# A hybrid attention and state-space block on eight cores: the conv blocks' silu moves from a tanh on ScalarE and a product on VectorE to one Silu on ScalarE

## The chip, the cores and the metric

One Trainium2 chip, all eight of its cores. Each core takes half of the sequence of one of four batch rows (1024 tokens) and needs no other core. The metric is the device time of one execution in microseconds, of the slowest core. Engines are called PE (TensorE), ACT (ScalarE), DVE (VectorE), POOL (GpSimd) and SP (SyncE), as in the profile.

## The reference, cut to what matters

One decoder layer. After an RMSNorm, one input projection gives q, k, v, z, xBC, dt and two gates. A sliding-window attention branch and a Mamba-2 branch are computed, gated and merged, and an output projection, a SwiGLU FFN and a per-layer embedding gate follow. The change lies at the head of the Mamba-2 branch:

```python
def causal_depthwise_conv(x, w, bias):
    out = lax.conv_general_dilated(
        x, w[:, None, :], window_strides=(1,), padding=[(CONV_WIDTH - 1, 0)],
        dimension_numbers=('NWC', 'WIO', 'NWC'), feature_group_count=x.shape[-1])
    return out + bias
...
        xbc = jax.nn.silu(causal_depthwise_conv(xbc, conv_w[i], conv_b[i])).astype(f32)
        xs, bm, cm = jnp.split(xbc, [D_INNER, D_INNER + SSM_GROUPS * D_STATE], axis=-1)
```

The conv has four taps per channel and 3072 channels, 24 blocks of 128. The kernel uses silu(c) = (c/2)(1 + tanh(c/2)).

## The kernel before, in words

Channels lie on partitions and a core's 1024 tokens along the free dimension. Weights (bf16) come in chunks of 256 columns (1 MB) through a ring of four buffers, which POOL fills. The stages are: norm and attention projections (to about 200 us); the **conv stage** with the attention work woven in (about 200 to 650 us); a barrier of all engines; the chunked scan (to about 840 us); then the gates, the output projection, the FFN and the embedding gate.

In the early stages the order of the work is a list TICKS that every engine walks in the same order. A tick is one projection of PE, 16 matmuls of 128x512 (`early_proj`, line 584). 32 ticks make q, k, v and dt; then come 88 **conv ticks**, here numbered 0 to 87: conv block n (44 in all: 20 of the previous half's tokens, "p", and 24 of this core's, "m") has the ticks 2n and 2n + 1, one for each half of its tokens. The result waits in one of three PSUM banks (`pacc`). Of a conv block:

- ACT copies each half out of PSUM (`evac`, L1052), at the odd tick also makes the first tap over the whole 128x1024 block (`first_tap`, L1058), and then the tanh of the block before (`tanh_half`, L1065).
- DVE adds the other three taps (`taps`, L1366), and then multiplies (1 + tanh) by the conv result of the block before, to bf16 (`silu`, L1386). At the start DVE halves the conv weights in the constants, so that the taps give c/2. (The bias is halved with them: 120 columns, the weights' 96 and the bias's 24.)
- POOL copies the three columns of history in front of the block (L1771) and saves the last three of a "p" block (L1775). Three buffers `pre` and three `cacc` (NB = 3) go round; `silu(n)` gives a pair of them free, for `evac` and for POOL.

Woven between them, by ticks:

- Scores of 32 attention units, each at the conv tick 1 + (13n)//5 of PE (`scores`, L669 and L671) into `pair`, which is two PSUM banks in one buffer, so that scores(n + 1) waits until the exponentials of n have read it. DVE takes the maxima at that tick (L1395); ACT takes four exponentials and one small one at the next tick (`exps`, L1074, L1076), as the last but one thing it does there. Units are 2 or 3 ticks apart. Three ticks after the scores come the transposes (PE L681, ACT copies L1083), after five the values (PE L693, DVE L1409 to L1411), and after every fourth unit a turn of the outputs (PE L701, ACT L1088).
- The state of the previous half, at the ticks 15 to 30, 33 to 40 and 43 to 50: PE transposes (L650, L651), DVE scales and copies (L1551, L1553), PE multiplies (L658) one tick later.
- dt of this half at the ticks 54 to 58 (an Exp and a Ln on ACT, L1092 and L1094; one more Exp at 57), and the split exponents at the ticks 60, 63, 66 and 69 (DVE L1427 to L1434, ACT L1108, L1109).

ACT walks an odd tick in this order: `evac`, `first_tap`, `tanh_half` of the block before, then `exps` if it is their tick, then the copies. Each engine works strictly in order, so that a wait holds up all that stands behind it. Transposes and values share two PSUM banks (`paux`). Before an activation whose function isn't in the table that ScalarE has loaded, the compiler puts an ACT_TABLE_LOAD, which bears the line of that activation.

Of the kernel before, what the change touches and what calls it, by code (L numbers as in the profile page):

```python
# [147 lines left out]
def build(NT):  # L148
# [33 lines left out]
    with st:  # L182
# [6 lines left out]
        def sem(name):  # L189
            return st.enter_context(nc.semaphore(name))  # L190
# [202 lines left out]
        s_halo = sem("conv_halo_saved")  # L393
        s_tap = sem("conv_first_tap")
        s_conv = sem("conv_taps")
        s_th = sem("conv_tanh")
        s_silu = sem("conv_silu")
        s_arep = sem("exponent_a_by_row")
        s_spl = sem("exponent_split")
# [134 lines left out]
        with nc.Block() as block:  # L534
# [3 lines left out]
            def _(e):  # L538
# [243 lines left out]
                        ins = e.transpose(out=bk[:, i * 128:(i + 1) * 128], in_=vg[n % 2][:, i * 128:(i + 1) * 128], identity=identb)  # L782
                    ins.then_inc(s_vt, 1)

                e.wait_ge(s_cstb, 10)
                for i in range(2):
                    for j in range(4):
                        norm_sum(i, j)
# [218 lines left out]
            def _(e):  # L1007
# [38 lines left out]
                def evac(n, tg):  # L1046

                    key = ("x", n, tg)
                    e.wait_ge(s_pacc, pacc.filled(key))
                    if n >= NB and tg == 0:  # L1050
                        e.wait_ge(s_silu, n - NB + 1)
                    e.activation(out=pre[n % NB][:, 3 + tg * MW:3 + (tg + 1) * MW], in_=pacc.bank(key)[:, 0:MW], func=AF.Copy).then_inc(s_pacc_act, 1)  # L1052

                def first_tap(n):
# [2 lines left out]
                    e.wait_ge(s_pacc_act, pacc.freed(("x", n, NG - 1)))  # L1057
                    e.activation(out=cacc[n % NB], in_=pre[n % NB][:, 0:TK], func=AF.Identity, scale=C("convw", blk * 4, blk * 4 + 1), bias=C("convb", blk, blk + 1)).then_inc(s_tap, 1)  # L1058

                def tanh_half(n):  # L1060

                    e.wait_ge(s_conv, n + 1)
                    if n < NPB:
                        e.wait_ge(s_halo, n + 1)
                    e.activation(out=pre[n % NB][:, 3:3 + TK], in_=cacc[n % NB], func=AF.Tanh).then_inc(s_th, 1)  # L1065

                def exps(n):

# [83 lines left out]
                for t in range(NTK):  # L1152
                    what, a, b = TICKS[t]
                    for i in range(2, NJ):
                        if NORM_AT[i] in (t, t - 1):
                            squares(i, 2 * (t - NORM_AT[i]))
                            squares(i, 2 * (t - NORM_AT[i]) + 1)
                        if t == NORM_AT[i] + (2 if i < 4 else 3):
                            norm_root(i)
                    if what in ("q", "k"):  # L1160
                        rope_copy((what, a, b), MW)
                    elif what == "kp":
                        rope_copy((what, a, b), 128)
                    elif what == "v":
                        vcopy((what, a, b), a + 1)
                    elif what == "vp":
                        vcopy((what, a, b), 0)
                    elif what == "x":
                        tag, blk = CONVB[a]
                        if blk >= 20 and b == 0:  # L1170
                            key = ("h", blk)
                            e.wait_ge(s_pacc, pacc.filled(key))
                            e.activation(out=halo[:, blk, 0:3], in_=pacc.bank(key)[:, 1:4], func=AF.Copy).then_inc(s_pacc_act, 1)
                        evac(a, b)
                        if b == NG - 1:
                            first_tap(a)
                            if a >= 1:
                                tanh_half(a - 1)
                    if t == DTP:
                        dt_soft("p", dtv_p[:, 4, :, :], dtv_p[:, 0, :, :], 0, 0)  # L1180
                    if t == DTP + 2:
                        dt_sums("p", dtv_p)
                    if t == DTP + 3:
                        e.wait_ge(s_dt1, 3)
                        e.activation(out=dtv_p[:, 4, :, :], in_=dtv_p[:, 4, :, :], func=AF.Exp).then_inc(s_dt2, 1)
                    if t == DTM:
                        dt_soft("m", dtv_m[:, 7, :, :], dtv_m[:, 0, :, :], 4, 4)
                    if t == DTM + 2:
                        dt_sums("m", dtv_m)
                    if t == DTM + 3:  # L1190
                        e.wait_ge(s_dt1, 4 + 3)
                        e.activation(out=dtv_m[:, 4, :, :], in_=dtv_m[:, 7, :, :], func=AF.Exp).then_inc(s_dt2, 1)
                        e.activation(out=dtv_m[:, 5, :, :], in_=dtv_m[:, 3, :, :], func=AF.Exp).then_inc(s_dt2, 1)
                        e.activation(out=dtv_m[:, 2, :, :], in_=dtv_m[:, 2, :, :], func=AF.Exp).then_inc(s_dt2, 1)
                    if t in LR_TICK:
                        exponent_rows(LR_TICK[t])
                    if t - 1 in SC_TICK:
                        exps(SC_TICK[t - 1])
                    if t in PT_TICK:
                        probs_copy(PT_TICK[t])  # L1200
                    if t in AT_TICK:
                        outputs_copy(AT_TICK[t])
                    if t >= 2 and S1_TICK.get(t - 2, (0, 0))[1] == NT - 1:
                        g = S1_TICK[t - 2][0]
                        e.wait_ge(s_st_dve, g + 1)
                        e.activation(out=Sbf[:, g, :], in_=S32[:, g, :], func=AF.Copy).then_inc(s_sb, 1)
                tanh_half(NCB - 1)
                barrier(e, "act", 1)

                z_tanh(0)  # L1210
# [93 lines left out]
            def _(e):  # L1304
# [64 lines left out]
                        else:  # L1369
                            ins.then_inc(s_conv, 1)  # L1370

                def silu(n):

                    tag, blk = CONVB[n]
                    if tag == "p":
                        dst = XBX_p[blk // 4 % 2][:, blk % 4, :] if blk < 16 else XBB_p[:, blk % 2, :]
                    else:
                        dst = XBX[:, blk, :] if blk < 16 else XBB[:, blk - 16, :]
                    e.wait_ge(s_th, n + 1)
                    if tag == "p" and blk >= 18:  # L1380
                        e.wait_ge(s_paux, paux.filled(("s1", (blk - 18) * NT + NT - 1)))
                    elif tag == "p" and 8 <= blk < 16:
                        e.wait_ge(s_paux, paux.filled(("s1", (blk // 4 - 2) * NT + NT - 1)))
                    elif tag == "m" and 8 <= blk < 16:
                        e.wait_ge(s_paux, paux.filled(("s1", 4 * NT - 1)))
                    e.scalar_tensor_tensor(out=dst, in0=pre[n % NB][:, 3:3 + TK], scalar=1.0, in1=cacc[n % NB], op0=ALU.add, op1=ALU.mult).then_inc(s_silu, 1)  # L1386

                def maxima(n):

                    a_ = ast[n % 2]  # L1390
# [89 lines left out]
                for dst, src in ((identb, CS("ident")), (rotmb, CS("rotm")), (quadb, C("quad")), (dhi, C("dcol")), (maskb[0], CS("amask")), (maskb[1], CS("amask0"))):  # L1480
                    e.tensor_copy(out=dst, in_=src).then_inc(s_cstb, 1)
                e.tensor_scalar(out=nsink, in0=C("sinks"), scalar1=-1.0, scalar2=None, op0=ALU.mult).then_inc(s_cstb, 1)
                o = CST["convw"][0]
                e.tensor_scalar(out=cst[:, o:o + 120], in0=cst[:, o:o + 120], scalar1=0.5, scalar2=None, op0=ALU.mult).then_inc(s_cstb, 1)
                e.wait_ge(s_cstb, 4)
                e.tensor_tensor(out=dlo, in0=C("dcol"), in1=dhi, op=ALU.subtract).then_inc(s_cstb, 1)
                e.wait_ge(s_aexp, 1)
# [7 lines left out]
                for t in range(NTK):  # L1495
# [65 lines left out]
                        maxima(SC_TICK[t])  # L1561
                    if what == "x" and b == NG - 1:
                        taps(a)
                        if a >= 1:
                            silu(a - 1)
                silu(NCB - 1)
                barrier(e, "dve", 1)
                z_silu(0)
                by_token(0)
# [446 lines left out]
```

## Time and profile before

| | us |
|---|---|
| median of 3 runs (lowest, highest) | 2428.74 (2427.42, 2846.66) |
| the profiled execution's own time | 2428.59 |
| its span, on core 5, the slowest | 2427.0 |
| the span on the other cores | 2413.7 to 2426.7 |
| PE busy of the span | 2294.4 (95%) |
| DVE busy | 1096.7 (45%) |
| ACT busy | 638.4 (26%) |
| POOL busy | 639.4 (26%) |

The profiled execution took 2428.59 us, of which 2427.0 lie between the first and the last instruction of core 5. Shares over the span hide the stages: DVE's 45% are 75% in the conv stage and a third of the time later.

### The profile page before, as it was taken

To read this page: it belongs to the slowest core of one execution; us is meant where nothing else is said; L and a number is where in the kernel's file an instruction comes from. 1 tells how busy PE (TensorE), PEld (TensorE's weight loads), DVE (VectorE), ACT (ScalarE), POOL (GpSimd) and SP (SyncE) were. 2 spreads that over 40 slices of the span, in tenths; PEclk is the share of its full clock that TensorE was granted. 3 is DMA by queue.
4 is the path that set the end of the run, shared out by engine and by line. 5 is a ranking of instruction groups with operands and counts; after the bars stand their busy time and mean duration, and the time that the engine had idled before them with its cause. 6 is when DMAs were issued, how large, how long until landed. Compare 5 with 4: busy or idle time off the path is not lost.

```text
span 2427.0 us, 33857 instructions; the slowest of 8 cores (2413.7 to 2427.0 us)
## 1 busy us (share of the span) xinstructions
PE 2294.4 (95%) x12050; PEld 1094.5 (45%) x12050; DVE 1096.7 (45%) x1659; ACT 638.4 (26%) x1074; POOL 639.4 (26%) x681
## 2 busy tenths in 40 slices
PE   5979999999899999999999999999999999999995
PEld 3435444444455544444444444444444444444442
DVE  4685777677799711211133341322322322325546
ACT  3324545556577711010111100000000000002332
POOL 0450000010288711111124212012022021125565
PEclk8989999999899999999999999999999999999997
DMA  9324304132312243444475264334444334363403
GB/s 237 126 72 74 66 12 79 36 70 53 61 41 41 47 94 70 79 78 80 77 165 124 51 122 84 73 70 76 81 73 84 70 70 87 70 116 59 87 18 122
DMA packets 34180, 193.72 MB, mean 80 GB/s; under 512 B 4064, under 2 KB 6496, under 8 KB 15072
## 3 DMA queue, kind: packets, MB, share of 16 engines
q0 software_dynamic: 23360, 154.94, 35.1%
q1 hardware_dynamic: 10656, 36.61, 4.6%
q8 instruction: 101, 1.65, 0.3%
q14 instruction: 63, 0.52, 0.1%
HBM read 336.89 MB, written 8.39 MB: 142 GB/s over the span
## 4 chain that ended last, share of the span: by engine, by line
PE 84%; DVE 9%; issue 3%; ACT 2%; POOL 1%; DMA 0%; DVEq 0%; SPq 0%; ACTq 0%; POOLq 0%
PE pb L576 49%; PE pb L938 12%; PE pb L584 11%; PE pb L742 4%; DVE arena L1343 2%; PE pb L631 1%; DVE arena L1366 1%; DVE arena L1619 1%; PE pair L671 1%; DVE arena L1458 1%; PE pair L669 1%; PE pb L622 1%; DVE arena L1386 1%; DMA arena<-xq 0%; PE pb L681 0%
## 5 line engine op out<-in xcount | busy, mean ns | idle before, releaser
L576 PE MATMUL pb<-arena 128*128 128x512 bf16 x5632 | 1224.6, 379 | 7.5 <-ACT arena L1291 3.9
L576 PEld LDWEIGHTS pb<-arena 128*128 128x128 bf16 x5632 | 551.1, 98 | 675.3 <-issue 14.7
L584 PE MATMUL pb<-arena 128*128 128x512 bf16 (+1 forms) x1760 | 407.9, 388 | 19.6 <-DVE arena L1343 13.3
L938 PE MATMUL pb<-arena 128*128 128x512 bf16 x1408 | 305.2, 379 | 7.9 <-DVE arena L1651 6.7
L584 PEld LDWEIGHTS pb<-arena 128*128 128x128 bf16 x1760 | 171.0, 100 | 221.9 <-issue 46.5
L1276 ACT ACTIVATE arena<-pb 128x512 f32<-128x512 f32 x88 | 52.2, 597 | 785.5 <-DVE pb L1630 785.5
L1611 DVE TENSOR_TENSOR arena<-pb,arena 128x512 f32<-128x512 f32 x224 | 154.8, 691 | 224.9 <-PE pb L938 151.9
L938 PEld LDWEIGHTS pb<-arena 128*128 128x128 bf16 x1408 | 137.3, 98 | 175.9 <-issue 11.7
L1630 DVE TENSOR_TENSOR pb<-pb,arena 128x512 f32<-128x512 f32 x120 | 83.7, 699 | 265.2 <-PE pb L576 264.7
L1366 DVE SCALAR_TENSOR_TENSOR arena<-arena 128x1024 f32<-128x1024 f32 x132 | 169.6, 1285 | 41.5 <-ACT arena L1058 31.4
L1875 POOL TENSOR_TENSOR arena<-arena 128x512 f32<-128x512 f32 x88 | 111.0, 1263 | 235.2 <-ACT arena L1276 235.2
L1651 DVE TENSOR_TENSOR arena<-pb,arena 128x512 bf16<-128x512 f32 x88 | 60.9, 692 | 245.3 <-PE pb L576 241.5
L1858 POOL TENSOR_TENSOR arena<-arena 128x512 f32<-128x512 f32 x90 | 114.8, 1275 | 81.4 <-ACT arena L1256 80.3
L1240 ACT ACTIVATE arena<-pb 128x512 f32<-128x512 f32 x64 | 38.2, 597 | 327.3 <-PE pb L576 327.3
L742 PE MATMUL pb<-arena 128*128 128x512 bf16 x512 | 118.3, 385 | 0.5 <-issue 0.5
L1256 ACT ACTIVATE arena<-arena 128x512 f32<-128x512 f32 x96 | 60.3, 628 | 164.7 <-DVE arena L1611 162.0
L1602 DVE TENSOR_TENSOR arena<-pb,arena 128x512 f32<-128x512 f32 x32 | 22.1, 691 | 179.8 <-PE pb L576 179.8
L1686 POOL DMA_DIRECT2D arena<-w_in x52 | 28.6, 551 | 244.1 <-PE pb L584 118.9
L1052 ACT ACTIVATE arena<-pb 128x512 f32<-128x512 f32 x88 | 52.5, 600 | 153.4 <-PE pb L584 153.4
L1595 DVE TENSOR_TENSOR arena<-pb,arena 128x512 f32<-128x512 f32 x32 | 22.1, 691 | 133.5 <-PE pb L576 133.5
L742 PEld LDWEIGHTS pb<-arena 128*128 128x128 bf16 x512 | 49.0, 99 | 55.8 <-issue 4.3
L1686 POOL DMA_DIRECT2D arena<-w_up x22 | 11.7, 532 | 227.4 <-PE pb L938 119.0
(205 smaller groups left out, 2079.9 us busy)
## 6 DMA issues: line engine op xcount, KB each, us to landing
arena<-w_in POOLq DMA_DIRECT2D x52, 1024.0 KB, 8.7
arena<-w_gate POOLq DMA_DIRECT2D x22, 1024.0 KB, 8.9
arena<-w_up POOLq DMA_DIRECT2D x22, 1024.0 KB, 8.3
arena<-w_down POOLq DMA_DIRECT2D x20, 1024.0 KB, 8.5
arena<-xq SPq DMA_DIRECT2D x4, 2048.0 KB, 15.5
arena<-xpq SPq DMA_DIRECT2D x4, 2048.0 KB, 9.8
arena<-w_ssd_br POOLq DMA_DIRECT2D x8, 1024.0 KB, 8.2
arena<-w_o POOLq DMA_DIRECT2D x8, 1024.0 KB, 12.7
```

What stands on the lines that cost most here:

```text
L576: ins = e.matmul(out=bk[:, 0:MW], lhsT=wb[:, k, cb * 128:(cb + 1) * 128], rhs=src[:, k, tg * MW:(tg + 1) * MW], start=(k == 0), stop=(k == ...
L584: ins = e.matmul(out=bk[:, 0:b - a], lhsT=wb[:, k, cb * 128:(cb + 1) * 128], rhs=src[:, k, a:b], start=(k == 0), stop=(k == KC - 1))
L742: ins = e.matmul(out=bk, lhsT=UT[:, k, cs], rhs=w[:, k], start=(k == 0), stop=(k == KC - 1))
L938: ins = e.matmul(out=bk[:, 0:MW], lhsT=wdn[cp][0][:, k, cb * 128:(cb + 1) * 128], rhs=ACTT[:, ring + k, tg * MW:(tg + 1) * MW], start=(k = ...
L1052: e.activation(out=pre[n % NB][:, 3 + tg * MW:3 + (tg + 1) * MW], in_=pacc.bank(key)[:, 0:MW], func=AF.Copy).then_inc(s_pacc_act, 1)
L1256: e.activation(out=sq[i % 2], in_=H[:, m, tg * MW:(tg + 1) * MW], func=AF.Square, scale=D ** -0.5).then_inc(s_hq, 1)
L1366: ins = e.scalar_tensor_tensor(out=cacc[s], in0=pre[s][:, j:j + TK], scalar=C("convw", blk * 4 + j, blk * 4 + j + 1), in1=cacc[s], op0=ALU ...
L1611: e.tensor_tensor(out=hv, in0=acc.bank(key)[:, 0:MW], in1=hv, op=ALU.add).then_inc(s_acc_dve, 1)
L1630: e.tensor_tensor(out=bk, in0=bk, in1=rsH[:, tg, :], op=ALU.mult).then_inc(s_gn, 1)
L1651: e.tensor_tensor(out=ACTT[:, ring + pp * 2 + cb, tg * MW:(tg + 1) * MW], in0=acc.bank(key)[:, 0:MW], in1=sgf[cb][tg], op=ALU.mult).then_i ...
L1858: e.tensor_tensor(out=ssum[:, tg, :], in0=ssum[:, tg, :], in1=sq[i % 2], op=ALU.add).then_inc(s_hs, 1)
L1875: e.tensor_tensor(out=sgf[cb][tg], in0=sgf[cb][tg], in1=rsH[:, tg, :], op=ALU.mult).then_inc(s_sr, 1)
```

## The change

ACT makes silu of a conv block in one instruction (AF.Silu, 128x1024, f32 to bf16), straight into the buffer that DVE's product filled, at the place in its order where the tanh stood. DVE's product goes, and so does the halving of the conv weights and bias at the start (one 128x120 instruction), with its count in the semaphore that PE waits for first. The semaphore between tanh and product goes too. The waits that DVE's product had (that the transposes of the previous user of the target buffer are done) move to ACT. The wait for POOL's saved history, which stood before the tanh because the tanh overwrote `pre`, moves to `evac` three blocks later. `s_silu`, which PE, POOL and ACT wait for, is now raised by ACT.

```diff
@@ block.tensor
-                e.wait_ge(s_cstb, 10)
+                e.wait_ge(s_cstb, 9)
@@ block.scalar, evac
                     if n >= NB and tg == 0:
                         e.wait_ge(s_silu, n - NB + 1)
+                        if n - NB < NPB:
+                            e.wait_ge(s_halo, n - NB + 1)
                     e.activation(out=pre[n % NB][:, 3 + tg * MW:3 + (tg + 1) * MW], in_=pacc.bank(key)[:, 0:MW], func=AF.Copy).then_inc(s_pacc_act, 1)
@@ block.scalar
-                def tanh_half(n):
-
+                def silu(n):
+
+                    tag, blk = CONVB[n]
+                    if tag == "p":
+                        dst = XBX_p[blk // 4 % 2][:, blk % 4, :] if blk < 16 else XBB_p[:, blk % 2, :]
+                    else:
+                        dst = XBX[:, blk, :] if blk < 16 else XBB[:, blk - 16, :]
                     e.wait_ge(s_conv, n + 1)
-                    if n < NPB:
-                        e.wait_ge(s_halo, n + 1)
-                    e.activation(out=pre[n % NB][:, 3:3 + TK], in_=cacc[n % NB], func=AF.Tanh).then_inc(s_th, 1)
+                    if tag == "p" and blk >= 18:
+                        e.wait_ge(s_paux, paux.filled(("s1", (blk - 18) * NT + NT - 1)))
...
+                    e.activation(out=dst, in_=cacc[n % NB], func=AF.Silu).then_inc(s_silu, 1)
@@ block.vector
-                def silu(n):
...
-                    e.wait_ge(s_th, n + 1)
...
-                    e.scalar_tensor_tensor(out=dst, in0=pre[n % NB][:, 3:3 + TK], scalar=1.0, in1=cacc[n % NB], op0=ALU.add, op1=ALU.mult).then_inc(s_silu, 1)
-                o = CST["convw"][0]
-                e.tensor_scalar(out=cst[:, o:o + 120], in0=cst[:, o:o + 120], scalar1=0.5, scalar2=None, op0=ALU.mult).then_inc(s_cstb, 1)
@@ the walks over the ticks
-                                tanh_half(a - 1)
+                                silu(a - 1)
-                tanh_half(NCB - 1)
+                silu(NCB - 1)
...
-                        if a >= 1:
-                            silu(a - 1)
-                silu(NCB - 1)
```

## Rows read from the trace of the kernel before

**Rows 1.** The page, busy time of each engine over the span of core 5.

```profile
PE 2294.4 (95%) x12050; PEld 1094.5 (45%) x12050; DVE 1096.7 (45%) x1659; ACT 638.4 (26%) x1074; POOL 639.4 (26%) x681
```

**Rows 2.** Windows, core 5: conv stage, a piece of it; clock, DMA share, GB/s last.

```profile
205.00:651.00 446.00, 415.59 (x2643) 204.47 (x2642) 332.64 (x466) 249.53 (x405) 30.70 (x103) 0.97 0.31 57
...
315.00:325.00 10.00, 8.04 (x48) 3.78 (x47) 8.56 (x13) 2.49 (x4) 0.00 (x0) 0.84 0.00 0
```

**Rows 3.** The chain that ended last, conv stage alone, by line.

```profile
by line: PE pb L584 48.1%; issue 10.2%; DVE arena L1366 6.5%; PE pair L671 3.7%; PE pair L669 3.4%; DVE arena L1386 3.1%; PE pb L681 2.5%; DVE arena L1395 2.2%; ACT arena L1074 2.1%; PE pb L693 2.1%; DVE arena L1551 1.4%; PE pb L658 1.2%; A
```

**Rows 4.** Groups of ACT and DVE in the conv stage: busy us, mean ns, idle before.

```profile
L1074 ACT ACTIVATE arena<-pair,arena 128x256 bf16<-128x256 f32 x128 | 49.8, 473 | 0.0
L1065 ACT ACTIVATE arena<-arena 128x1024 f32<-128x1024 f32 x44 | 45.9, 1042 | 2.4 <-DVE arena L1366 2.4
...
L1065 ACT ACT_TABLE_LOAD x2 | 2.6, 1283 | 0.0
L1094 ACT ACT_TABLE_LOAD x1 | 1.3, 1283 | 0.1
...
L1366 DVE SCALAR_TENSOR_TENSOR arena<-arena 128x1024 f32<-128x1024 f32 x132 | 169.6, 1285 | 41.5 <-ACT arena L1058 31.4 <-DVE arena L1366 0.5
L1386 DVE SCALAR_TENSOR_TENSOR arena<-arena 128x1024 bf16<-128x1024 f32 x44 | 53.7, 1220 | 0.2 <-ACT arena L1065 0.2
```

**Rows 5.** Waits of PE in the conv stage: us in total, times, longest.

```profile
PE pb L658 <- DVE arena L1553: 8.2, 6, 1.7
PE pair L669 <- ACT arena L1074: 6.9, 8, 1.7
...
PE pb L693 <- DVE arena L1553: 3.3, 2, 2.0
PE pb L701 <- DVE arena L1429: 3.1, 1, 3.1
```

**Rows 6.** Timeline of ACT: the tanh with a table load ahead, and without.

```profile
220.26 1.24 ACT L1058 ACTIVATE arena<-arena 128x1024 f32<-128x1024 f32 x1
221.52 1.28 ACT L1065 ACT_TABLE_LOAD   x1
222.81 1.06 ACT L1065 ACTIVATE arena<-arena 128x1024 f32<-128x1024 f32 x1
...
229.32 1.24 ACT L1058 ACTIVATE arena<-arena 128x1024 f32<-128x1024 f32 x1
230.47 1.04 ACT L1065 ACTIVATE arena<-arena 128x1024 f32<-128x1024 f32 x1
```

**Rows 7.** Groups over the whole span: a table load of the FFN's Silu.

```profile
L1276 ACT ACT_TABLE_LOAD x1 | 1.3, 1283 | 4.9 <-DVE pb L1630 4.9
```

**Rows 8.** Timeline, ACT and PE: conv tick 7 and the scores of tick 8.

```profile
237.51 0.60 ACT L1052 ACTIVATE arena<-pb 128x512 f32<-128x512 f32 x1 [2.67 <-PE pb L584]
...
239.35 1.04 ACT L1065 ACTIVATE arena<-arena 128x1024 f32<-128x1024 f32 x1
240.29 1.55 ACT L1074 ACTIVATE arena<-pair,arena 128x256 bf16<-128x256 f32 x4
...
241.99 0.38 PE L669 MATMUL pair<-arena 128*128 128x512 bf16 x1 [1.12 <-ACT arena L1074]
```

**Rows 9.** The chain in order of time: start us, us, projections of 16 matmuls.

```profile
322.54 4.88 PE pb L584 x16
...
343.01 3.45 PE pb L584 x16
...
458.42 5.14 PE pb L584 x16
...
549.07 5.94 PE pb L584 x16
```

**Rows 10.** Timeline, end of the conv stage: last tanh and last product.

```profile
645.78 1.06 ACT L1065 ACTIVATE arena<-arena 128x1024 f32<-128x1024 f32 x1 [2.40 <-DVE arena L1366]
...
647.01 1.23 DVE L1386 SCALAR_TENSOR_TENSOR arena<-arena 128x1024 bf16<-128x1024 f32 x1 [0.19 <-ACT arena L1065]
```

More of the change, by code:

```diff
@@ L395, in build @@
         s_conv = sem("conv_taps")
-        s_th = sem("conv_tanh")
         s_silu = sem("conv_silu")
@@ L1058, in first_tap @@
                     e.activation(out=cacc[n % NB], in_=pre[n % NB][:, 0:TK], func=AF.Identity, scale=C("convw", blk * 4, blk * 4 + 1), bias=C("convb", blk, blk + 1)).then_inc(s_tap, 1)
-                def tanh_half(n):
-                    e.wait_ge(s_conv, n + 1)
-                    if n < NPB:
-                        e.wait_ge(s_halo, n + 1)
-                    e.activation(out=pre[n % NB][:, 3:3 + TK], in_=cacc[n % NB], func=AF.Tanh).then_inc(s_th, 1)
+                def silu(n):
[4 more added lines that the diff above has]
+                        dst = XBX[:, blk, :] if blk < 16 else XBB[:, blk - 16, :]
+                    e.wait_ge(s_conv, n + 1)
+                    if tag == "p" and blk >= 18:
+                        e.wait_ge(s_paux, paux.filled(("s1", (blk - 18) * NT + NT - 1)))
+                    elif tag == "p" and 8 <= blk < 16:
+                        e.wait_ge(s_paux, paux.filled(("s1", (blk // 4 - 2) * NT + NT - 1)))
+                    elif tag == "m" and 8 <= blk < 16:
+                        e.wait_ge(s_paux, paux.filled(("s1", 4 * NT - 1)))
+                    e.activation(out=dst, in_=cacc[n % NB], func=AF.Silu).then_inc(s_silu, 1)
                 def exps(n):
@@ L1370, in taps @@
                             ins.then_inc(s_conv, 1)
-                def silu(n):
[L1374 to L1378, printed above, removed]
-                    e.wait_ge(s_th, n + 1)
[L1380 to L1385, printed above, removed]
-                    e.scalar_tensor_tensor(out=dst, in0=pre[n % NB][:, 3:3 + TK], scalar=1.0, in1=cacc[n % NB], op0=ALU.add, op1=ALU.mult).then_inc(s_silu, 1)
                 def maxima(n):
```

## The prediction, made before the changed kernel was run

> **What bounds the kernel now.** I read the busy shares first: PE works 95% of the span, DVE 45%, ACT 26% [rows 1]. The change touches only the conv stage, so the windows come next. There PE is busy 415.6 of 446.0 us, DVE 332.6 and ACT 249.5, at a mean granted clock of 0.97 [rows 2]: PE is the bound, DVE the second, and at most 446.0 - 415.6 = 30 us of PE's idle time and 0.03 x 446 = 13 us of its clock can be won. A projection of 16 matmuls takes 3.45 us [rows 9], which is 16 x 512 / 3.45 = 2374 columns per us, the 2.4 GHz level.
>
> The chain through this stage lies on PE for the most part, but DVE's product L1386 holds 3.1% of it, 13.8 us, and ACT's exponentials L1074 2.1%, 9.4 us [rows 3]. So 13.8 / 1.22 = 11 of the 44 products stand on the path. The waits of PE name the places: the state matmuls L658 wait for DVE's copy L1553 6 times, the values L693 for the same copy twice, the turned outputs L701 once for 3.1 us for DVE's split; and the scores L669 wait for ACT's exponentials 8 times, 6.9 us in all [rows 5].
>
> **What goes from DVE.** 44 products of 1.22 us, 53.7 us [rows 4]. They lie behind the taps of a block and ahead of DVE's work for PE in the next tick, so that a late product delays that work. A wait shrinks by at most 1.22 us: L658 6 x 1.22 = 7.3 (8.2 were waited), L693 2 x 1.22 = 2.4, L701 1.2 [rows 5]; three more of these waits, each between 1.2 and 1.4 us, are too small to stand among the rows and give 3 x 1.2 = 3.6. The sum is 14.5 us, and the product's share of the chain says 13.8. I take -14. The bounds are 0 (if other lateness fills the place) and -20 (all these waits gone). The instruction that halves the constants runs while the first x is still on its way, and counts as nothing; if that cover were gone it would be under 1 us. The other 33 products are hidden behind PE now, and their going gives nothing.
>
> **What ACT gets.** The Silu takes the tanh's place: 128x1024 from SBUF. The output is bf16 instead of f32, and the trace doesn't show that form of Silu. A tanh takes 1.04 us, the f32 to f32 first tap 1.24 with its two pointer operands [rows 4, 6]. I take 1.04 and no difference; the bounds are -0.2 and +0.2 us each, which only counts where ACT is on the path (11 places at most, so 2 us either way).
>
> The table is another matter. Before, ACT's stage has 3 table loads [rows 4]: Tanh and Exp alternate all through it and share a table, and only dt's Ln breaks that. Silu is another function. Walking the ticks: 32 exponential units and 43 silus inside the ticks (one more at the end) alternate so that between any two units at least one silu lies. The first unit, at tick 2, finds dt's table; then each change of function is a load. I count 65 loads instead of 3 between the first projection and the barrier. From row to row, a load makes the step from one activation to the next 222.81 - 220.26 = 2.55 us instead of 230.47 - 229.32 = 1.15, so it costs 1.40 us [rows 6]. In all 62 x 1.40 = 87 us more for ACT. With 249.5 + 62 x 1.28 = 329 us busy of 446 ACT isn't the bound of the stage, about level with DVE, which falls to 332.6 - 53.7 = 279. But a load stands behind the wait of its activation: the FFN's load waited 4.9 us for DVE first and ran then [rows 7], so no load hides in a wait.
>
> Where does ACT have no slack? In the scores. Unit n + 1's scores need the bank that the exponentials of n read. With units 3 ticks apart PE has a whole tick (3.45 us or more) to spare. With 2 ticks between them (n mod 5 = 0 or 2), PE wants the bank one tick after the exponentials' own. The exponentials of 13 units have that: at the ticks 2, 7, 15, 20, 28, 33, 41, 46, 54, 59, 67, 72 and 80. At an odd one ACT has evacuation, first tap and tanh ahead of them; the rows of tick 7 show it: evacuation at 237.51, exponentials from 240.29, scores only at 241.99 after a wait of 1.12 us [rows 8]. The odd ones are 7, 15, 33, 41, 59 and 67, six, and six of the 8 waits [rows 5] lie just there; the other two, at 2 and 54, come with dt.
>
> - Six odd places: a load ahead of the silu and one ahead of the exponentials, 2 x 1.40 each, and all of it on PE, since PE waits there already: 6 x 2.80 = +16.8 us.
> - Five even places (20, 28, 46, 72, 80; tick 2 gets no load, and 54 has dt's load now as before): one load ahead of the exponentials. After the end of the projection ACT then needs 0.6 + 1.40 + 1.6 = 3.6 us, and PE comes to the scores after 3.45 to 4.4. With a little backlog of the tick before I take 0.5 us each, +2.5; the bounds are 0 and 5 x 1.4 = 7.
> - The other places have a tick to spare: 0. Their cover is that tick. ACT's longest pair of ticks is 2 x 0.6 + 1.15 + 0.95 + 1.6 + 2 x 1.0 (copies) + 2.8 = 9.7 us, and PE's with two projections, scores, transposes and state some 9.4; a pair without a unit follows soon, in which ACT catches up.
>
> The six waits become 0.3 to 1.7 plus 2.8, that is 3 to 4.5 us long. What does PE's clock do? After a wait of 1.96 us for DVE the projection at 322.54 took 4.88 us instead of 3.45, with the granted clock of that window at 0.84 [rows 2, 9]: a part of it ran at the 1.2 GHz level. The one at 458.42 took 5.14, and the one after the 3.1 us wait 5.94 [rows 5, 9]. So long waits cost 1.4 to 2.5 us more, while after tick 7's wait of 1.12 us nothing was lost. I take 1.5 for each of the six new ones, +9 (bounds 0 and 6 x 2.5 = 15), and give back 5 us for the DVE waits that shrink (1.4 + 1.7 there, and about 2 of the third's 2.5; bounds 0 and 5.6).
>
> **The moved waits.** The waits for transposes that move to ACT are over when it comes to them: the tightest, silu of block 10 at tick 23, wants the transposes of tick 22. If one were late, ACT's copies and exponentials would stand behind it. The wait for POOL's history now stands three blocks later, 6 ticks, against the one block before: nothing. PE, POOL and `evac` get silu from ACT earlier than from DVE: they weren't on the path. At the stage's end the last tanh started at 645.78 and the last product ended at 647.01 + 1.23 = 648.24 [rows 10]; the last silu ends at 646.8, so the barrier falls 1.4 us earlier. No load precedes it (silus alone from tick 83 on), but the scan's first Exp now finds Silu's table and loads, 1.4 us. Together 0, bounds -1.4 and +1.4.
>
> **Sum.** -14 + 16.8 + 2.5 + 9 - 5 + 0 = +9.3 us. Against the profiled execution's 2428.59 (its span 2427.0 plus 1.6 around it; the median of the runs is 2428.74, the same), that is 2437.9, and I say **2438 us**.
>
> **A rule on the switch.** The trace's 1.40 us per load is from its rows. The Trainium skill ("ScalarE: Activation LUTs", What ACT_TABLE_LOAD costs) puts 1283 ns on the load, which this trace shows to the nanosecond, and a drain of about 1.38 us besides, 2.66 us for a switch. By that rule the 17 loads that I put on PE would each cost some 1.26 us more, an estimate near 2459; it is rival 5's mechanism. The rows show the next activation right behind the load, so I stay with them. The same page's Table sets section advises to batch activations by set, not by function, which speaks against this change.
>
> **Rivals.**
> 1. *Relief wins.* The table loads are mostly swallowed, as PE's waits at odd ticks overlap those for DVE that they replace, and no clock is lost. For: three of the six places (15, 33, 41) lie among the DVE-bound ticks, and a late PE there gives DVE time to catch up. Against: the six waits are there already, and lengthen. It gives -14 - 5 + 0 to 16.8, so 2410 to 2426; say 2420.
> 2. *No switch.* Silu would share Exp's table, or be made as a tanh. Then only the relief stays: 2428.6 - 14 - 5 - 1.4 = 2408. Against: Silu in the FFN and Ln in the conv stage come with loads [rows 4, 7]; only Tanh is seen to lie beside Exp without one. Nothing in the rows alternates Silu with Exp, so it can't be shut out.
> 3. *Loads spread.* ACT falls behind in runs of pairs with units, so that evacuations, first taps and with them the taps come late, and every unit costs: 31 units x 1.4 on top of the silus' six, 43 + 8 + 12 of clock - 14 = +49 at most, half of it likelier: 2438 to 2476, say 2455.
> 4. *ACT becomes the bound* (slower). In the stage's ticks with units, ACT's copies free `paux` and `pacc`; if its order keeps it at work or in waits for longer than PE's tick, each load lands on the path. It decides when ACT's pair (9.7 us and the waits in it) is longer than PE's 9.4 in most of the 31 pairs: 62 x 1.40 = 87, and 87 - 14 - 5 = +68: 2497. For: 9.7 is above 9.4. Against: that is the worst pair; its mean over 13 ticks is 50 us of ACT's against some 59 of PE's.
>
> 5. *A dearer switch.* The engine would empty itself at each load, so that the step over a load grows by as much again as in the rows: 17 x 1.4 = 24 us more on PE's path, 2462. Against: all loads in the stage before show the next activation 1.29 us after the load's start, where ACT had no other wait.
>
> **How the numbers follow.** The measurement tells about 2% from no change, 48 us. Forecast (2428 to 2448) 0.48; relief 0.17; no switch 0.03; loads spread 0.17; ACT the bound 0.11; dearer switch 0.04. The range 2412 to 2470 leaves out most of rival 4, the tips of 2 and 3: near 0.2. Faster by over 2% would need more than all the idle time of PE that the change can reach: 0.01. Slower by over 2% is rival 4 and the tip of 3: 0.12. Within 2%: 0.87.
>
> **What would show it.** 65 loads of 1.28 us in the stage, L1386 gone, the waits for L1553 under 4 us in all; the scores' waits for the exponentials at some 24 us, 3 to 4.5 us at six places and slight at others; slower projections (over 4.5 us) behind those. Wrong it would be if the loads are few, if waits of PE for evacuations or for ACT's copies appear in number, or if the scores' waits stay at 7 us.

## The result, and the profile after

The changed kernel takes 2443.47 us in the median of 7 runs, against 2428.71 for the one before: 1.0056 of its time, with a 95% interval of 1.0038 to 1.0073. The medians lie 14.8 us apart, and the ratio makes 13.6 us, where 9.3 were forecast: no change by the 2% that the forecast's chances go by, and a small loss by the finer interval. Some executions of a program on eight cores run with a lower clock on a whole die, and the comparisons leave those out. The profiled execution took 2443.47 us, with a span of 2441.9 on core 3, against 2427.0 on core 5 before.

The page of the kernel after, busy time of each engine; the counterpart of [rows 1]:

```profile
PE 2302.0 (94%) x12050; PEld 1096.6 (45%) x12050; DVE 1047.4 (43%) x1614; ACT 723.4 (30%) x1137; POOL 642.2 (26%) x681
```

DVE lost 49 us (44 products of 1220 ns make 53.7; consecutive instructions overlap by some 0.1 us, which busy time counts once), ACT gained 85, PE 8. The windows of core 3, as [rows 2]: the stage, then a piece of it (PE, PEld, DVE, ACT, POOL busy; clock, DMA share, GB/s):

```profile
205.00:665.00 460.00, 422.38 (x2619) 204.06 (x2619) 283.69 (x422) 330.95 (x465) 33.13 (x101) 0.95 0.30 55
240.00:250.00 10.00, 8.83 (x41) 3.62 (x42) 3.60 (x7) 2.21 (x6) 0.00 (x0) 0.66 0.48 93
```

Both windows start at 205 us and end at the barrier, 14 us apart, and the mean granted clock fell from 0.97 to 0.95. The stage itself grew by more, since this core came to it 2.4 us earlier. From ACT's first evacuation of a conv tick to its last, core 5 before (L1052) and core 3 after (L1053):

```profile
201.87 0.58 ACT L1052 ACTIVATE arena<-pb 128x512 f32<-128x512 f32 x1
...
639.59 0.60 ACT L1052 ACTIVATE arena<-pb 128x512 f32<-128x512 f32 x1 [3.05 <-PE pb L584]
```

```profile
199.51 0.58 ACT L1053 ACTIVATE arena<-pb 128x512 f32<-128x512 f32 x1
...
654.08 0.60 ACT L1053 ACTIVATE arena<-pb 128x512 f32<-128x512 f32 x1 [3.04 <-PE pb L583]
```

That is 437.7 us before and 454.6 after, +16.9. The earlier start isn't the change's doing: cores of both kernels reach this point at 197 to 203 us, the later ones at a lower granted clock until then. Groups of ACT there, as [rows 4]:

```profile
L1084 ACT ACTIVATE arena<-pair,arena 128x256 bf16<-128x256 f32 x128 | 50.2, 475 | 0.4
L1075 ACT ACTIVATE arena<-arena 128x1024 bf16<-128x1024 f32 x44 | 46.3, 1053 | 2.8 <-DVE arena L1376 2.5
L1075 ACT ACT_TABLE_LOAD x33 | 42.3, 1283 | 0.6
L1084 ACT ACT_TABLE_LOAD x30 | 38.5, 1283 | 0.5
```

Silu (L1075) costs 1053 ns where the tanh cost 1042, so the bf16 output costs nothing that the rows show. There are 33 loads ahead of silus and 30 ahead of exponentials, two more at dt's Exps: 65 in the stage, as counted. Waits of PE, as [rows 5] (L668 are the scores, L692 the values, L657 the state, L700 and L649 transposes, L728 the scan's first exponents):

```profile
PE pair L668 <- ACT arena L1084: 18.9, 11, 3.1
...
PE pb L700 <- DVE arena L1423: 2.7, 1, 2.7
PE pb L649 <- ACT arena L1093: 2.5, 1, 2.5
PE pb L692 <- ACT arena L1098: 2.1, 1, 2.1
PE pb L692 <- DVE arena L1545: 1.8, 2, 1.2
PE pb L728 <- ACT arena L1146: 1.3, 1, 1.3
PE pb L657 <- DVE arena L1545: 1.1, 2, 0.6
```

The waits for DVE's copy (L1545) fell from 12.7 us to 3.6, those for ACT's exponentials rose from 6.9 to 18.9, and ACT's copy of the probabilities (L1093) and the load ahead of the scan's first Exp (L1146) appear as new releasers. The wait for ACT's copy of the turned outputs (L1098) was there before, at 0.7 us, and grew to 2.1. The timeline of ACT and PE at conv tick 7, the counterpart of [rows 8]:

```profile
235.95 1.24 ACT L1059 ACTIVATE arena<-arena 128x1024 f32<-128x1024 f32 x1
...
237.10 1.04 ACT L1075 ACTIVATE arena<-arena 128x1024 bf16<-128x1024 f32 x1
...
238.16 1.28 ACT L1084 ACT_TABLE_LOAD   x1
239.46 1.57 ACT L1084 ACTIVATE arena<-pair,arena 128x256 bf16<-128x256 f32 x4
...
241.17 0.58 PE L668 MATMUL pair<-arena 128*128 128x512 bf16 x1 [2.55 <-ACT arena L1084]
```

Here the reader sees the price and the forecast's slip in one. PE's wait grew from 1.12 to 2.55, by 1.43 us, one load. The forecast had two. The silu has none ahead of it, since the unit before lies three ticks back and the silu of tick 5 has already brought its table. Only at tick 59, where dt's Exp of tick 57 stands in between, are there two:

```profile
516.86 1.28 ACT L1075 ACT_TABLE_LOAD   x1
518.16 1.06 ACT L1075 ACTIVATE arena<-arena 128x1024 bf16<-128x1024 f32 x1
519.23 1.28 ACT L1084 ACT_TABLE_LOAD   x1
520.53 1.57 ACT L1084 ACTIVATE arena<-pair,arena 128x256 bf16<-128x256 f32 x4
...
522.24 0.38 PE L668 MATMUL pair<-arena 128*128 128x512 bf16 x1 [3.08 <-ACT arena L1084]
```

The chain in order of time, two of the nine slow projections (3.45 us at the 2.4 GHz level), as [rows 9]; the first stands behind the wait at tick 7, in the window with the clock at 0.66:

```profile
243.93 5.32 PE pb L583 x16
...
283.39 4.38 PE pb L583 x16
```

One more thing is in the spans of the cores. In the same execution four cores need 2427 us and core 3 needs 2442, with the same instructions, and with waits of PE in the stage that agree to 2 us (32.8 us on core 0, 30.8 on core 3):

```profile
core 0: 2427.4 us, clock 0.983
...
core 3: 2441.9 us, clock 0.976
```

The wait of 2.55 us at tick 7 is there on all of them; behind it core 2's projection takes 3.45 us, with a granted clock of 1.00 from 240 to 250 us, and core 3's takes 5.32, with 0.66. So beside the time of the slowest core I use a second measure below, the shortest span that any core had in any run: the time with the least clock lost. Before it is 2413.0, after 2426.5: +13.5.

### The profile page after: what moved, and what is told of

It reads as the page before. It is cut to its first block, busy times and chain, and to the rows that moved or that the text cites. A ratio compares the mean times of both kernels' runs of the same rounds, so it can differ in the third digit from the quotient of the medians.

```text
span 2441.9 us, 33831 instructions; the slowest of 8 cores (2426.5 to 2441.9 us)
## 1 busy us (share of the span) xinstructions
PE 2302.0 (94%) x12050; PEld 1096.6 (45%) x12050; DVE 1047.4 (43%) x1614; ACT 723.4 (30%) x1137; POOL 642.2 (26%) x681
## 4 chain that ended last, share of the span: by engine, by line
PE 84%; DVE 7%; ACT 4%; issue 3%; POOL 0%; DMA 0%; DVEq 0%; SPq 0%; ACTq 0%; POOLq 0%
PE pb L575 49%; PE pb L937 12%; PE pb L583 11%; PE pb L741 4%; DVE arena L1353 2%; PE pb L630 1%; DVE arena L1608 1%; ACT arena L1084 1%; PE pair L670 1%; PE pair L668 1%; ACT L1084 1%; DVE arena L1376 1%; DVE arena L1452 1%; PE pb L621 1%; ACT arena L1075 1%
## 5 line engine op out<-in xcount | busy, mean ns | idle before, releaser
L583 PE MATMUL pb<-arena 128*128 128x512 bf16 (+1 forms) x1760 | 413.9, 392 | 16.6 <-DVE arena L1353 13.4
L1376 DVE SCALAR_TENSOR_TENSOR arena<-arena 128x1024 f32<-128x1024 f32 x132 | 169.7, 1285 | 61.8 <-ACT arena L1059 52.2
L1675 POOL DMA_DIRECT2D arena<-w_in x52 | 28.6, 551 | 284.3 <-PE pb L583 158.9
L1053 ACT ACTIVATE arena<-pb 128x512 f32<-128x512 f32 x88 | 52.5, 605 | 98.4 <-PE pb L583 98.4
## 6 DMA issues: line engine op xcount, KB each, us to landing
arena<-w_o POOLq DMA_DIRECT2D x8, 1024.0 KB, 10.9
```

The costliest lines, as they stand in the source:

```text
L583: ins = e.matmul(out=bk[:, 0:b - a], lhsT=wb[:, k, cb * 128:(cb + 1) * 128], rhs=src[:, k, a:b], start=(k == 0), stop=(k == KC - 1))
L1376: ins = e.scalar_tensor_tensor(out=cacc[s], in0=pre[s][:, j:j + TK], scalar=C("convw", blk * 4 + j, blk * 4 + j + 1), in1=cacc[s], op0=ALU ...
```

## The experiments

"Fastest" is the lowest time of a run, which is that of its slowest core; "shortest" is the shortest span of any core. "Stage" is the conv stage from the first evacuation to the last, in the profiled execution, on the core where it was shortest; behind it stand PE's waits in it (each over 0.15 us) and the mean granted clock. Ratios are against the kernel before on the same chip; where there is none, a single run counts.

| | ratio (95%) | fastest, us | shortest, us | stage, us (waits; clock) |
|---|---|---|---|---|
| before | | 2425.9 | 2413.0 | 429.9 (25.8; 0.992) |
| before, on the chip of c1 and c2 | | 2420.5 | 2412.7 | |
| the change | 1.0056 (1.0038 to 1.0073) | 2440.6 | 2426.5 | 442.1 (32.8; 0.981) |
| a1, Tanh in Silu's place | 0.9944 (0.9922 to 0.9966) | 2407.9 | 2401.5 | 418.2 (14.1; 0.992) |
| a2, loads alone | | 2449.8 | 2441.6 | 457.5 (42.1; 0.970) |
| a3, exponentials ahead of silu | | 2432.2 | 2415.3 | 430.4 (23.5; 0.984) |
| a4, units shifted | 0.9970 (0.9943 to 0.9997) | 2422.3 | 2415.1 | 424.6 (19.8; 0.988) |
| b1, before, units shifted | 1.0033 (0.9975 to 1.0092) | 2428.7 | 2421.5 | 432.6 (24.4; 0.980) |
| a5, ten loads aside | 1.0070 (1.0041 to 1.0099) | 2443.0 | 2432.4 | 449.7 (34.7; 0.970) |
| a6, four loads in place | 1.0129 (1.0078 to 1.0179) | 2455.3 | 2440.5 | 458.5 (38.3; 0.952) |
| b2, product on POOL | 1.0319 (1.0271 to 1.0367) | 2505.4 | 2487.7 | 485.7 (58.7; 0.937) |
| c1, a4 with silus in pairs | 1.0064 (1.0033 to 1.0094) | 2433.6 | 2426.0 | 437.5 (27.6; 0.973) |
| c2, a3 with silus put off | 0.9955 (0.9924 to 0.9987) | 2416.6 | 2409.0 | 425.2 (18.8; 0.988) |

Two notes on reading it. The wait at the first unit is 1.7 to 1.9 us on some cores and 3.4 on others, in the kernel before as in the changed one, so 1.5 us of a difference in waits can be that alone. And b1 and a4 have their first unit two ticks earlier, so that some work moves out of their stage; compare them with each other.

**a1: no switch of tables.**

```diff
-                    e.activation(out=dst, in_=cacc[n % NB], func=AF.Silu).then_inc(s_silu, 1)
+                    e.activation(out=dst, in_=cacc[n % NB], func=AF.Tanh).then_inc(s_silu, 1)
```

> The changed kernel with Tanh in Silu's place, so that no table is switched between the conv blocks and the exponentials; what is computed there is tanh instead of silu. Theory (loads on PE's path at the scores, and slower projections behind the longer waits; the relief of DVE is real): about 2413 us (2428.7 less 11.6 us of PE's waits for DVE, less some 4 of clock), 3 table loads in the conv stage, scores waiting 7 us in all for the exponentials, under 5 us waited for DVE's copy L1545. Rival (the relief is worth nothing, other lateness fills it): 2428. Rival (the Silu instruction or its moved waits cost, not the loads): stays near 2443.

Waits of PE in a1:

```profile
PE pair L668 <- ACT arena L1084: 6.9, 8, 1.7
...
PE pb L692 <- DVE arena L1545: 1.8, 2, 1.2
...
PE pb L657 <- DVE arena L1545: 1.1, 2, 0.6
```

As expected: the scores wait 6.9 us again, DVE's copy is waited for as little as in the changed kernel, and the time is 11.5 us (shortest) to 13.6 us (0.0056 of 2428) under the kernel before. The relief of DVE is real and worth that; the Silu instruction itself and the moved waits cost nothing that shows. Between a1 and the change lie 25 us (shortest), all from the tables; what a1 computes is a tanh, which only serves the comparison.

**a2: the loads without the relief.**

```diff
-                    e.activation(out=pre[n % NB][:, 3:3 + TK], in_=cacc[n % NB], func=AF.Tanh).then_inc(s_th, 1)
+                    e.activation(out=pre[n % NB][:, 3:3 + TK], in_=cacc[n % NB], func=AF.Silu).then_inc(s_th, 1)
```

> The kernel before with Silu in place of the conv blocks' tanh, and DVE's product kept; it computes (1 + silu(c/2)) c/2. Only the table loads are added. Theory (loads and relief add up): 2428.7 + 12 of waits at the scores + 4 for ACT's copies + 8 of clock + 1.4 at the scan's start = 2454, scores waiting about 19 us. Rival (PE's waits for ACT and for DVE overlap, so that the loads cost little beside a loaded DVE): 2440 or less.

2449.8 us, 4 under what was expected, and a shortest span of 2441.6, 28.6 over before. With a1's -11.5 the sum is +17.1, against +13.5 measured for both together: the two effects overlap by 3.6 us and otherwise add up. That the loads hide beside a loaded DVE is out. (a2 too only serves the comparison; it isn't a silu.)

**a3: exponentials ahead of the silu of their tick.**

```diff
                             first_tap(a)
+                            if t - 1 in SC_TICK and t != DTM:
+                                exps(SC_TICK[t - 1])
                             if a >= 1:
                                 silu(a - 1)
...
-                    if t - 1 in SC_TICK:
+                    if t - 1 in SC_TICK and (what != "x" or b != NG - 1 or t == DTM):
                         exps(SC_TICK[t - 1])
```

> The changed kernel with the exponentials of an odd tick ahead of that tick's silu instead of behind it; same number of table loads to within one or two. Theory (the exponentials' latency at the six places where units are 2 ticks apart sets PE's wait): each of these waits shrinks by the silu's 0.95 us, 2.4 where a load stood ahead of the silu too, so 18.9 us become 12 and with some clock it is 2434 us. Rival (ACT's work as a sum is too long, loads cost wherever they stand): stays at 2443, as ACT does the same work. A later silu costs nothing in either.

```profile
PE pair L668 <- ACT arena L1084: 11.3, 9, 3.4
...
PE pb L692 <- ACT arena L1098: 3.5, 1, 3.5
PE pb L649 <- ACT arena L1093: 2.5, 1, 2.5
```

63 loads instead of 65, the same work in another order, and 11 us less (2415.3 against 2426.5 shortest; 2432.2 where 2434 was expected). The scores' 11.3 us hold 3.4 at the first unit, where the changed kernel's 18.9 hold 1.9, so the places that the order touches fell by more than the totals. The waits for the copies didn't fall: 2.5 us as before, and 3.5 in place of 2.1. ACT's sum isn't what costs; what stands between a projection and the exponentials that PE wants next is.

**a4 and b1: the units shifted.**

```diff
-        SC_TICK = {X0 + 1 + (13 * n) // 5: n for n in range(4 * NT)}
+        SC_TICK = {X0 - 1 + (8 * n) // 3: n for n in range(4 * NT)}
```

> The changed kernel with the 32 attention units placed so that every pair that is 2 ticks apart has its exponentials at an even tick, where no first tap and no silu stand ahead of them (units at -1, 1, 4, 7, 9, ... instead of 1, 3, 6, 8, 11, ...: 10 such pairs instead of 13); still about 60 loads. Theory (PE pays for a load only where exponentials at an odd tick are wanted one tick later): scores' waits fall from 18.9 us to under 4, the slow projections behind them go, about 2424 us. Rival (loads spread over all units, or ACT is the bound): 2440 and more.

> The kernel before with the units shifted as in a4 (units 2 ticks apart have their exponentials at even ticks). Theory: its scores' waits of 6.9 us fall to about 1, DVE's waits of 18 us stay: 2421 to 2424. If the switch of tables were free in a4, a4 would beat this by the relief of DVE, 14 us; I expect a4's 2423 to be within 3 us of it.

Waits of PE in a4:

```profile
PE pb L700 <- DVE arena L1423: 4.7, 1, 4.7
PE pb L692 <- DVE arena L1545: 4.2, 4, 1.8
PE pb L700 <- DVE arena L1545: 3.5, 1, 3.5
PE pair L668 <- ACT arena L1084: 3.2, 6, 0.9
```

and in b1:

```profile
PE pb L693 <- DVE arena L1553: 5.6, 4, 2.0
...
PE pb L701 <- DVE arena L1429: 5.5, 1, 5.5
PE pb L701 <- DVE arena L1553: 4.7, 1, 4.7
PE pb L658 <- DVE arena L1553: 4.1, 4, 1.3
```

a4 did what was expected: 61 loads, and the scores' waits down to 3.2 us. Against the kernel before the two measures disagree: the ratio is just under 1, and the shortest span is 2.1 us longer, so it is about level with it. b1 missed. The scores' waits went there too, but DVE's lateness took their place, with waits of 5.5 and 4.7 us for the turned outputs where there were 3.1 and 1.2, and it gains nothing (shortest 2421.5, against 2413.0). That a4 would come within 3 us of it missed as well: with units in these places the change is worth 6 us (2421.5 to 2415.1 shortest; the stage 432.6 to 424.6), where with the old places it costs 13.5 (429.9 to 442.1). The same edit, the other sign. The ratios alone don't show this, since their intervals overlap; the spans and the stages do.

**a5 and a6: more loads, aside and in place.**

```diff
                     if t - 1 in SC_TICK:
                         exps(SC_TICK[t - 1])
+                    elif t - X0 in (24, 50, 76, 84, 86):
+                        e.activation(out=junk, in_=C("gfin", 0, 8), func=AF.Exp)
```

and in a6 with (14, 32, 40, 66) for the ticks.

> The changed kernel with five tiny Exp activations (8 columns) at even conv ticks without a unit (24, 50, 76, 84, 86), whose next silu then has to load its table again: 10 more table loads, 14 us more of ACT's time, none of them ahead of exponentials that are wanted one tick later. Theory: nothing on PE, 2441 to 2444. Rival (ACT's sum counts): 10 x 1.4 = 14 us more, 2456.

> The same with the tiny Exp at the even conv ticks 14, 32, 40 and 66, the ticks ahead of four of the six odd places where units are 2 ticks apart: 8 more table loads, 4 of them ahead of the silu of such a place. Theory: these four waits of the scores (1.8, 1.8, 1.9 and 2.6 us) grow by 1.4 each to 3.2 to 4, 5.6 us in all, and with slower projections up to 3 us of clock: 2449 to 2452. Rival (the sum of ACT's work counts, wherever a load stands): 8 x 1.4 = 11 us, 2454, and more than that for the ten loads of the run beside it.

a6, ACT and PE at conv tick 15, where the wait was 1.78 in the changed kernel:

```profile
280.54 1.28 ACT L1076 ACT_TABLE_LOAD   x1
281.83 1.06 ACT L1076 ACTIVATE arena<-arena 128x1024 bf16<-128x1024 f32 x1
282.91 1.28 ACT L1085 ACT_TABLE_LOAD   x1
284.20 1.57 ACT L1085 ACTIVATE arena<-pair,arena 128x256 bf16<-128x256 f32 x4
...
285.92 0.38 PE L669 MATMUL pair<-arena 128*128 128x512 bf16 x1 [3.20 <-ACT arena L1085]
```

The wait grew by 1.42, and so did the three others (1.77 to 3.20, 1.93 to 3.35, 2.55 to 3.97). The four make 5.7 us of the 14.0 by which a6's shortest span exceeds the change's; its clock is lower too (0.956 to 0.975 on the cores of its profiled run, against 0.976 to 0.983). The growth of the waits was forecast to a tenth; the 3 us of clock were not enough, and 2455.3 lies above the 2449 to 2452 that were expected. a5 missed: 0 was expected, and its shortest span is 5.9 us more. Its trace has one wait for ACT's copy at 3.5 us where there were 2.1, the last scores wait 1.2 instead of 0.3, and one wait for DVE's copy 0.9 instead of 0.6. That is 2.6 us; the rest goes with a clock of 0.970 in the stage for 0.981. So its places weren't all aside. Still, ten loads cost 5.9 us and eight with four in place 14.0: it isn't their number.

```profile
PE pb L693 <- ACT arena L1099: 3.5, 1, 3.5
```

**b2: the product on POOL.**

```diff
-                    e.scalar_tensor_tensor(out=dst, in0=pre[n % NB][:, 3:3 + TK], scalar=1.0, in1=cacc[n % NB], op0=ALU.add, op1=ALU.mult).then_inc(s_silu, 1)
+                    chain(e.tensor_tensor(out=pre[n % NB][:, 3:3 + TK], in0=pre[n % NB][:, 3:3 + TK], in1=cacc[n % NB], op=ALU.mult))
+                    e.tensor_tensor(out=dst, in0=pre[n % NB][:, 3:3 + TK], in1=cacc[n % NB], op=ALU.add).then_inc(s_silu, 1)
```

> The kernel before with the conv blocks' product on POOL, as two instructions (t*c in place, then + c to bf16) of some 2.5 us each: DVE's relief without any table switch. Theory (DVE's product is what delays PE's waits for DVE): as the tanh run, 2415, if POOL keeps up (5 us of every 10, behind its weight sends). Rival (POOL and DVE disturb each other, or POOL's late silu holds up the state transposes and the weights' sends): 2430 or more, with longer taps on DVE.

Groups of DVE and POOL from 205 to 660 us:

```profile
L1366 DVE SCALAR_TENSOR_TENSOR arena<-arena 128x1024 f32<-128x1024 f32 x114 | 228.1, 2001 | 31.1 <-ACT arena L1058 23.2
...
L1702 POOL TENSOR_TENSOR arena<-arena 128x1024 bf16<-128x1024 f32 x37 | 92.7, 2504 | 5.6 <-POOL arena L1701 0.4
L1701 POOL TENSOR_TENSOR arena<-arena 128x1024 f32<-128x1024 f32 x37 | 78.5, 2123 | 157.1 <-ACT arena L1065 154.9 <-PE pb L681 2.2
```

The rival won: 2505.4 us. POOL has the time, but DVE's taps take 2001 ns in the mean instead of 1285 [rows 4]: some 95 us more on DVE (an estimate, 132 times the difference) for the 53.7 taken off. Taken one by one in the trace, the 44 taps with none of POOL's products beside them still take 1284 ns, and the 68 with POOL at work for half of their length or more take 2729. So b2 says nothing on what the relief alone would be worth; a1 does.

**c1: fewer loads.** Silus two at a time, on a4:

```diff
+        SILU_AT = (2, 4, 6, 8, 10, 12, 13, 15, 17, 19, 20) + tuple(range(22, 43, 2)) + (43,)
...
-                            if a >= 1:
-                                silu(a - 1)
+                            if a in SILU_AT:
+                                while silus < a:
+                                    silu(silus)
+                                    silus += 1
```

> a4 with the conv blocks' silus taken two at a time, every other block, so that some 20 of its 60 or so table loads go; same units, same results. Theory (a load costs only where exponentials or copies are waited for one tick later, and a4's ACT waits are down to 5 us): little is left to win, 2419 to 2424, though ACT is 28 us less busy. Rival (ACT's sum counts): 28 us less than a4, near 2400.

It has 43 loads for 61 and is 11 us longer than a4 (shortest 2426.0 against 2415.1). Both expectations missed. In its trace the values wait 4.1 us for ACT's copies once, where a4 had 1.7, transposes 1.8 anew, and the scores up to 1.7: two silus in one tick make a burst of 1 us more behind which the tick's copies stand, and the granted clock is 0.83 and 0.68 in the two windows of 10 us around the 4.1 us wait. One wait for DVE's split grew too, from 2.5 to 3.9 us. The stage is 12.9 us longer than a4's, and the waits in it went from 19.8 to 27.6 us.

```profile
PE pb L693 <- ACT arena L1099: 4.1, 1, 4.1
```

The Trainium skill ("ScalarE: Activation LUTs", Table sets: the hidden batching unit) advises to batch activations by set. The loads did go down with it; where ACT isn't the bound it is the latency of the batch that the time goes by, as c1 shows.

**c2: the exponentials' way kept clear, units where they were.**

```diff
                             if t - 1 in SC_TICK and t != DTM:
                                 exps(SC_TICK[t - 1])
-                            if a >= 1:
-                                silu(a - 1)
+                            if a not in (2, 19, 28, 32):
+                                while silus < a:
+                                    silu(silus)
+                                    silus += 1
```

> a3 (exponentials ahead of the silu) and, ahead of four of the six odd places (7, 41, 59, 67), the silu of the odd tick before is put off until behind the exponentials, so that they find their table loaded and have neither load nor silu in front. Units where they were. Theory: the scores' waits fall from a3's 11.3 us to about 7, at these four places to 0 to 0.9 each (the wait of the kernel before less the silu's 0.95); 2426 against a3's 2432, now at or just under the kernel before. Rival: no change from a3, as the number of loads falls by few.

On core 0, whose first unit waits 3.4 us as a3's does:

```profile
PE pair L668 <- ACT arena L1084: 7.5, 8, 3.4
```

Of the six odd places four have no wait above 0.3 us left; 3.4 of the 7.5 is the first unit beside dt. That is the 7 us that were expected, and 2416.6 is under the 2426. It comes out ahead of both kernels, by little over the one before: 0.9955 of it (0.9924 to 0.9987), shortest span 3.7 us under it on the same chip and 17.5 under the change.

## Why the prediction came out as it did

**What bounds the stage** held. PE's waits for DVE at L1553 and for the exponentials were the main terms, and both moved the way that was said. Of the signs, the 65 loads and the waits for L1553 under 4 us (3.6) came; the scores waited 18.9 us and not some 24, and of the six places one reached 3 us. A sign of being wrong came too, in small: the waits for ACT's copies.

**Relief: -14.** PE's waits for DVE were 12.7 (L1553), 4.5 (L1429) and 1.3 us (L1411), 18.5 in all; after, 6.9 are left: -11.6. The 1.3 at L1411 lie behind the last projection, where ACT, the taps and the barrier set the time and not PE, so -10.3 counts. a1 agrees: between a core of the kernel before and one of a1 with the same clock (0.992) and the same first wait the stage goes from 429.9 to 419.6 us. Right in kind, a third too large.

**Loads: 65, at 1.40 each.** 65 in the trace; PE's waits at the five single-load places grew by 1.42 to 1.44. The rival of a dearer switch, twice the step of the rows, is out: the growth at each place is one step of the rows. By the Trainium skill's figure ("ScalarE: Activation LUTs", What ACT_TABLE_LOAD costs) it would have been 2.66; its 1283 ns for the load itself agree with the trace, and for the step the measurement decides.

**Six odd places: +16.8.** This step failed in its size. "A load ahead of the silu and one ahead of the exponentials" is true of one place in six. The five others grew by one load: 5 x 1.43 + 2.85 = +10.0. The order of functions at these ticks, unit three ticks back, silu two ticks back, stood in the list that gave 65 and wasn't read there.

**Even places: +2.5.** Measured 0.9 + 0.3 = +1.2, at the ticks 72 and 80. Another 0.6 came at tick 69, where the next unit's exponentials are three ticks off but the split exponents stand in front, and 0.2 at the first unit, which differs so between cores of one kernel; with the odd places' 10.0 that is the +12.0 of the scores, where the forecast had +19.3.

**Other places: 0.** Wrong. PE waited for ACT's copies: 2.5 us at L649, where it hadn't waited, and 1.4 more at L692, together +3.9. The two `paux` banks are taken in turn by transposes, values and state, so a copy that comes late holds up PE as late exponentials do; the forecast looked at the scores alone.

**The stage's end: 0.** From the last evacuation to the scan's first matmul it is 10.9 us before and 10.6 after, so the barrier fell 0.3 us earlier and not 1.4. At the scan's first exponential PE waits 1.35 us for ACT's load where it waited 0.66 for POOL: +0.7. Together +0.4, within the bounds.

**Clock: +9 and -5.** This term was too small. On the chain, projections longer than 4.2 us number four before and nine after; their excess over 3.45 is 7.2 and 15.6 us: +8.4, against a net +4. And it isn't all. Of the stage's +16.9 us the waits make 5.5 (25.3 to 30.8 us); the other 11.4 are PE's own matmuls, which took longer at a mean granted clock of 0.947 instead of 0.973: by busy time the projections 7.6, the scores 2.9, others the rest. The slowest cores are the ones that lose most by the clock. Between those that lose least (core 7 before, core 0 after) the stage grows by 12.2 us, of which the waits make 7.0.

The sum by these parts, for the slowest cores of the two profiled executions: -10.3 of relief, +12.0 for the scores, +3.9 for the copies, +11.4 for the clock, -2.4 for the earlier start of the stage and +0.4 at its end make +15.0, and the spans differ by 14.9. The forecast of +9.3 for +14.8 had the scores too large by 7.3 us. The clock was too small by 7.4 and the copies by 3.9, the relief was too large by 3.7, and the start that happened to differ took 2.4 off what was measured. That it came within 6 us owes as much to their opposite signs as to the mechanism.

**The rivals.** Relief wins: only with the order changed (c2; a4 is about level). No switch: out by 65 loads; a1 shows what it would have been, 2408 to 2419, where the rival said 2408. Loads spread, ACT the bound: out as such, since a3 and c2 win back most of the time with 63 and 55 loads; of the first a part is true, at ACT's copies.

What stays open is the clock. In one execution cores with the same waits lose 15 us more or less, and the trace doesn't say why one core's projection behind a 2.55 us wait takes 5.32 us and another core's 3.45. The waits' part of the effect is shown, place by place. In the runs that only differ in waits for ACT, longer waits go with a lower clock and a stage that grows by more than they do (a1, the change, a6 in the table); but the clock's part was not varied by itself.

## What to carry to other kernels

An engine at a third of its time can still set the end: price an added latency at the buffers that are wanted one step later, and list for each of them what stands ahead on the engine, instead of multiplying a count by a price. Activations of different tables in one in-order queue are such latencies, since a load runs behind its activation's wait; ordering the awaited one first, with its table in place (c2), turned a loss of 13.5 us into a gain of about 4, where fewer loads in bursts (c1, against a4) made it worse. And when a step is reordered the sign of an unrelated edit may turn (a4 against b1), so the two have to be tried together.

## What was not expected of the hardware

- POOL slows DVE while both work on tensors in SBUF: with 128x1024 tensor-tensor work on POOL in the stage, DVE's taps went from 1285 to 2001 ns in the mean, and from 1284 to 2729 where POOL ran beside them (b2). The run's rival had this; the size was not expected.
- Within one execution cores of one die differ by 15 us of 2427, at clocks of 0.983 and 0.976, under identical work.
